# Sixteen first dots ahead of the indexer, the last gathered quarters behind the output product, and head 0's score tables first

## The chip, the cores and the metric

One core of one Trainium2 chip runs the whole kernel. The metric is the device time of one execution in microseconds, as the median of three runs. The profile shows the engines of that core: TensorE (PE), VectorE (DVE), ScalarE (ACT), GpSimd (POOL), SyncE (SP), and 16 DMA engines.

## The reference, cut to what matters

The input is one sequence of 512 tokens of width 1024, in fp32. A mixer (a gated recurrence and a sparse attention whose keys an indexer selects) gives a new `x`. Behind it stands a retrieval of single-neuron experts, and this change is about that retrieval:

```python
def peer_ffn(h, wq, subkeys, u, vtab):
    qry = (hf @ wq).reshape(T, PEER_HEADS, 2, PEER_DKEY // 2)
    sc = jnp.einsum('thpd,hpnd->thpn', qry, subkeys)
    s1, i1 = lax.top_k(sc[:, :, 0], 16)
    s2, i2 = lax.top_k(sc[:, :, 1], 16)
    cand = s1[..., :, None] + s2[..., None, :]        # 256 sums
    cidx = i1[..., :, None] * 128 + i2[..., None, :]
    top_s, pos = lax.top_k(cand, 16)
    eidx = take_along_axis(cidx, pos)
    gates = softmax(top_s)
    a = gelu(einsum('td,thkd->thk', xb, u[eb]))
    return einsum('thk,thkd->td', gb * a, vtab[eb])
```

Each token has 8 heads, and each head picks 16 experts. A row of `u` and a row of `v` (1024 floats each) belong to each expert. For 128 tokens one such row per token is 0.5 MB.

## The kernel before, in words

The tokens are four blocks of 128. **Block 0** has its mixer, its queries and its routing first. Its 128 `u` rows per token and 128 `v` rows per token are then gathered and used beside the indexer and the attention of blocks 1 to 3. **Blocks 1 to 3** come together behind the output product: queries, score tables, 24 heads (3 blocks of 8) of routing, gathers, dots and weighted sums.

**Rows of block 0.** POOL issues the gathers in the fixed order `FIRST_ROWS` (L221 to L226): for each quarter q (four rows of a head) four `u` rows, and from q = 6 on also the four `v` rows of quarter q - 6. A ring of 13 buffers (`RING0`) holds them, so gather number N waits until number N - 13 has been used (`slot_empty`, L649). DVE uses a `u` row in `dot0` (L1719). `go_on(rows)` (L1704) does the next dots, and at fixed rows also a part of the routing of the head after the next (`find0` parts 0 to 6, `weigh0`, `weights0`). `go_on` is called with 8 rows right behind the routing of heads 0 and 1 (L1788), with one row per round of `select` (16 rounds per block, L1642), two rows per attention head (L1610), one per product of the branches (L1803, L1809), and one per piece of the output product while rows are left (L1825).

PE uses a `v` row in `add_quarter` (L1203). It stands in `hook(q)` (L1220), which adds the `v` quarter q - 7. At q = 4u + 2 the hook spreads the weights of head u - 1 first (L1199), and at 4u + 3 it turns the numbers of head u + 1. The table `BESIDE` (L109 to L131) says where each hook q (a letter `q`) and each product of a branch gate (a letter `g`) stands in PE's and ACT's programs: "first" and "second" behind the index products of blocks 1 and 2, then ("head", b, h) in the attention, ("select", n) beside the selection for block 3, ("ya", j), ("yb", j), ("out", n), ("query", j). 39 hooks are placed, so the last (q = 38) adds `v` quarter 31.

**Queries.** PE makes 16 query products (`query(j)`, 8 matmuls of 384 columns). ACT copies each one to SBUF, and PE then makes the score table j from that copy (L1370 to L1374). Query j + 1 stands ahead of table j, so the copy of query j runs beside query j + 1. DVE's `route(0)` needs the tables 0 and 1, and `route(1)` needs 2 and 3.

**Gathers of blocks 1 to 3.** POOL takes over the expert numbers of a head when all 32 steps of its routing are done (`take_numbers`, L693), and the last of these steps makes the numbers. It gathers the `u` rows of heads 0 and 1 into 8 buffers, then their `v` rows: 8 without a wait, and from number 8 on behind the last query (L719) and the last use of block 0's rows. The other 22 heads gather `u` and `v` together, 1 MB per row, into 12 pair buffers. Gather m waits until pair m - 12 has been added by PE (L733).

**Weights.** A unit is two rows. DVE makes the two dots, ACT the Gelu, DVE the product with the gates (`weights`, L1883), ACT two diagonal matrices (L1031), PE adds the rows (`add_row`, L1380). DVE and ACT make the weights of unit n - 1 behind the dots of unit n. `finish_first` (L1893) closes block 0 on DVE. It stands behind the 32 dots of heads 0 and 1 and the last table.

Of the kernel before, what the change touches and what calls it, by code (L numbers as in the profile page):

```python
# [5 lines left out]
def hybrid_hgrn2_dsa_peer_kernel(  # L6
# [5 lines left out]
    ALU = mybir.AluOpType  # L12
# [101 lines left out]
    beside("first", "qqqqggggqgqgg")  # L114
    beside("second", "qgqgqgqgg")
# [3 lines left out]
    for n in range(4):  # L119
        beside(("select", n), "gq")  # L120
    for h in (1, 3, 5, 7):
        beside(("head", 3, h), "q")
# [4 lines left out]
    for n in range(4):  # L127
        beside(("out", n), "q")
    for j in range(5):
        beside(("query", j), "q")  # L130
# [83 lines left out]
    plan(("qry", 0), "A")  # L214
    for j in range(16):
        if j + 1 < 16:
            plan(("qry", j + 1), "A")
        plan(("sc", j), "A")
        plan_beside(("query", j))
# [8 lines left out]
    LAST = NG * PH  # L228
    UNITS = [(head, (2 * p, 2 * p + 1)) for head in range(2, LAST) for p in range(PK // 2)]
    UNITS[-SINGLE // 2:] = [(LAST - 1, (k,)) for k in range(PK - SINGLE, PK)]  # L230

# [21 lines left out]
    with ctx:  # L253
# [366 lines left out]
        def _(pool):  # L620
# [72 lines left out]
            def take_numbers(head):  # L693
                now = idx_now[:, head % 2 * PK:(head % 2 + 1) * PK]
                pool.wait_ge(route_step, (head + 1) * ROUTE_STEPS)
# [41 lines left out]
        def _(act):  # L737
# [280 lines left out]
            take_q(0)  # L1018
            for j in range(16):
                if j + 1 < 16:  # L1020
                    take_q(j + 1)
                if j in (3, 5):
                    gates_exp(PH + j // 2)
# [6 lines left out]
                beside(("query", j))  # L1030
# [22 lines left out]
            for n, (head, ks) in enumerate(UNITS):  # L1053
# [3 lines left out]
                if n:  # L1057
                    diagonals(n - 1)
                if ks[-1] == 11 and head + AHEAD < LAST:
                    gates_exp(head + PH + 1 + AHEAD)  # L1060
            diagonals(len(UNITS) - 1)

        @block.tensor
        def _(pe):
# [299 lines left out]
            query(0)  # L1364
            pe.wait_ge(sk_in, 16)
            for j in range(16):
                if j + 1 < 16:
                    query(j + 1)
# [6 lines left out]
                beside(("query", j))  # L1375
# [23 lines left out]
        def _(dve):  # L1399
# [388 lines left out]
            go_on(8)  # L1788
# [23 lines left out]
            for n in range(4):  # L1812
                for b in LATER:
# [11 lines left out]
                    if row_now[0] < PK * PH:  # L1825
                        go_on(1)
            weights0(PH - 1)
            for b in LATER:
                h2_block(b, x2[:, b - 1, :], h2[:, b - 1, :])

# [11 lines left out]
            def route_part(head, part):  # L1842
# [19 lines left out]
                if part == 3:  # L1862
                    step_(V.tensor_scalar(s.part_u, s.pos, PK - 1, None, ALU.bitwise_and))
                    key_of(step_, s, 1)
                    dve.wait_ge(route_x, head + (PH + 1))
# [4 lines left out]
                    step_(V.scalar_tensor_tensor(out=ei[:, head * PK:(head + 1) * PK], in0=s.number[:, 0, :],  # L1870
# [120 lines left out]
```

## Time and profile before

| | us |
|---|---|
| median of 3 runs (1882.41 to 1889.58) | 1883.09 |
| the profiled execution | 1885.19 |
| its span | 1883.5 |
| PE busy | 1529.9 |
| DVE busy | 1258.9 |
| POOL busy | 779.2 |
| ACT busy | 422.2 |

The profiled execution lasts 1.7 us longer than its span and 2.1 us longer than the median. Roughly, the span has these stretches: to 396 us the mixer of block 0 and its routing, to 665 us the indexer and attention of blocks 1 and 2 and the selection for block 3, to 715 us the attention of block 3, to 820 us the branch and output products, to 940 us queries and tables, to 1883 us the gathered rows of blocks 1 to 3. The whole-span shares say little here, because each of these stretches waits for something else. The views to read are the timelines of single engines with the idle time before each instruction, and the chain that ended last.

### The profile page before, as it was taken

The numbers are of one execution on the slowest core, as the hardware profiler recorded it, in microseconds if no ns is written. First come the engines' busy times: TensorE is split into PE (matmuls) and PEld (weight loads), VectorE is DVE, ScalarE is ACT, GpSimd is POOL, SyncE is SP. The second block draws the span as 40 slices with busy tenths as digits, with TensorE's granted clock in tenths as the row PEclk, the third lists the DMA queues.
The fourth block names the chain that finished last, engine by engine and source line by source line (L and its number), as shares of the span: only waits on it lengthen the run. The fifth ranks groups of instructions, "written<-read, shape, count | busy, mean of one in ns | idle before, by whom it ended". The sixth has DMA issues, their size and how long they took to land.

```text
span 1883.5 us, 15346 instructions
## 1 busy us (share of the span) xinstructions
PE 1529.9 (81%) x4780; PEld 744.5 (40%) x4780; DVE 1258.9 (67%) x3089; ACT 422.2 (22%) x1044; POOL 779.2 (41%) x721
## 2 busy tenths in 40 slices
PE   5999889897768579999999777777777677777777
PEld 2544654753334235665643332232233223323232
DVE  5456322569867966636757777777777777777754
ACT  2105422112122023021232222222222222222211
POOL 1000000343667747634765444444444454444441
PEclk8999989898868779989999999999999999999999
DMA  9852224686888959966999999999999999999995
GB/s 356 301 183 89 90 112 181 247 323 209 322 326 309 404 212 381 412 265 240 400 383 422 422 421 421 422 421 422 420 422 422 421 421 418 406 423 401 422 417 243
DMA packets 121907, 637.18 MB, mean 338 GB/s; under 512 B 15457, under 2 KB 15585, under 8 KB 72161
## 3 DMA queue, kind: packets, MB, share of 16 engines
q0 software_dynamic: 96768, 536.91, 71.0%
q1 hardware_dynamic: 25058, 99.29, 13.8%
q8 instruction: 38, 0.62, 0.1%
q14 instruction: 43, 0.35, 0.0%
HBM read 634.06 MB, written 2.10 MB: 338 GB/s over the span
## 4 chain that ended last, share of the span: by engine, by line
PE 40%; DMA 35%; DVE 17%; issue 3%; POOL 2%; ACT 2%; SPq 1%; DVEq 0%; ACTq 0%; POOLq 0%
PE PS L1079 20%; DMA WR<-in_peer_uv,idx_now 17%; PE PS L1384 12%; DMA MODS<-in_peer_uv,idx_now 9%; DMA FQ<-in_peer_uv,idx_now 4%; DVE WR L1725 3%; DVE WR L1880 2%; PE PS L1349 2%; DMA WR<-in_peer_u,AI 2%; PE PS L1213 2%; DVE VG L1641 1%; DVE selw L1640 1%; PE PS L1085 1%; DMA WR<-in_w_packed 1%; POOL WR L679 1%
## 5 line engine op out<-in xcount | busy, mean ns | idle before, releaser
L1384 PE MATMUL PS<-WR,SM 128*128 128x512 f32 x1056 | 499.6, 622 | 141.0 <-ACT SM L1032 140.9
L1880 DVE CUSTOM_DVE_ANT_0 WR<-WR,HT 128x1024 f32<-128x1024 f32 x264 | 320.6, 1225 | 151.3 <-DMA WR<-in_peer_uv,idx_now 139.3
L701 POOL DMA_INDIRECT WR<-in_peer_uv,idx_now x232 | 269.0, 1160 | 311.3 <-PE PS L1384 295.1
L1384 PEld LDWEIGHTS PS<-WR,SM 128*128 128x128 f32 x1056 | 200.4, 197 | 438.0 <-issue 221.0
L664 POOL DMA_INDIRECT WR<-in_peer_u,AI x119 | 133.6, 1122 | 234.4 <-DVE onorm L1691 118.8
L1055 ACT ACTIVATE aw<-aw 128x2 f32<-128x2 f32 x177 | 36.0, 203 | 689.4 <-DVE aw L1880 689.4
L1079 PE MATMUL PS<-HT,WR 128*128 128x384 f32 (+1 forms) x464 | 175.9, 540 | 3.9 <-DVE SM L1581 3.7
L1725 DVE CUSTOM_DVE_ANT_0 WR<-WR,MODS 128x1024 f32<-128x1024 f32 x119 | 145.0, 1224 | 39.1 <-DMA WR<-in_peer_u,AI 36.3
L679 POOL DMA_INDIRECT WR<-in_peer_v,idx_now x118 | 129.7, 1099 | 86.5 <-PE PS L1213 33.8
L1384 PE MATMUL PS<-FQ,SM 128*128 128x512 f32 x240 | 111.7, 609 | 27.3 <-ACT SM L1032 27.3
L1032 ACT ACTIVATE SM<-ident,aw 128x128 f32<-128x128 f32 x384 | 130.0, 386 | 16.6 <-PE PS L1384 12.1
L1079 PE MATMUL PS<-WR,HT 128*128 128x512 f32 (+1 forms) x320 | 128.3, 561 | 0.0
L1079 PEld LDWEIGHTS PS<-HT,WR 128*128 128x128 f32 x464 | 91.6, 199 | 88.1 <-issue 51.2
L1384 PE MATMUL PS<-XR,SM 128*128 128x512 f32 x120 | 65.3, 670 | 45.7 <-ACT SM L1032 45.7
L701 POOL DMA_INDIRECT FQ<-in_peer_uv,idx_now x60 | 72.4, 1207 | 66.4 <-PE PS L1384 62.0
L1079 PE MATMUL PS<-FQ,WR 128*128 128x384 f32 x256 | 88.5, 501 | 0.7 <-ACT FQ L749 0.7
L1079 PEld LDWEIGHTS PS<-WR,HT 128*128 128x128 f32 x320 | 61.4, 194 | 62.9 <-issue 61.0
L1880 DVE CUSTOM_DVE_ANT_0 FQ<-FQ,HT 128x1024 f32<-128x1024 f32 x60 | 72.5, 1224 | 18.6 <-DMA FQ<-in_peer_uv,idx_now 17.4
L1384 PEld LDWEIGHTS PS<-FQ,SM 128*128 128x128 f32 x240 | 44.5, 192 | 93.1 <-issue 47.4
L632 POOL MEMSET SM<- 128x512 f32 x1 | 0.5, 524 | 194.6 <-PE PS L1085 194.6
L1079 PEld LDWEIGHTS PS<-FQ,WR 128*128 128x128 f32 x256 | 48.8, 196 | 36.7 <-issue 6.9
L1880 DVE CUSTOM_DVE_ANT_0 MODS<-MODS,HT 128x1024 f32<-128x1024 f32 x30 | 36.8, 1225 | 34.8 <-DMA MODS<-in_peer_uv,idx_now 34.8
(323 smaller groups left out, 2067.3 us busy)
## 6 DMA issues: line engine op xcount, KB each, us to landing
WR<-in_w_packed SPq DMA_DIRECT2D x31, 1024.0 KB, 7.9
WR<-in_w_in SPq DMA_DIRECT2D x4, 4096.0 KB, 13.6
XR<-in_w_ada SPq DMA_DIRECT2D x16, 1024.0 KB, 5.2
WR<-in_w_ada SPq DMA_DIRECT2D x4, 2048.0 KB, 13.3
WR<-in_w_out SPq DMA_DIRECT2D x1, 4096.0 KB, 13.6
WR<-in_peer_uv,idx_now POOLq DMA_INDIRECT x232, 18.3
WR<-in_w_in SPq DMA_DIRECT2D x1, 3072.0 KB, 12.3
FQ<-in_w_packed SPq DMA_DIRECT2D x3, 1024.0 KB, 7.1
```

Source lines behind the costliest of these rows:

```text
L664: pool.indirect_dma_start(row0(number), None, peer_u[0], bass.IndirectOffsetOnAxis(ap=ei0[:, head * PK + k:head * PK + k + 1], axis=0))\
L679: pool.indirect_dma_start(row0(number), None, peer_v[0], bass.IndirectOffsetOnAxis(ap=now[:, g:g + 1], axis=0))\
L701: pool.indirect_dma_start(at, None, table[0], bass.IndirectOffsetOnAxis(ap=index, axis=0)).then_inc(arrived, 16)
L1032: nc.scalar.activation(diag[:, k, :], ident[:, :], ACT.Copy, scale=aw[:, 2 * PK + k:2 * PK + k + 1]).then_inc(diag_ready, 1)
L1055: nc.scalar.activation(aw[:, PK + ks[0]:PK + ks[-1] + 1], aw[:, ks[0]:ks[-1] + 1], ACT.Gelu)\
L1079: ins = nc.tensor.matmul(ps[:, 0:n], lhsT, rhs, start=i == 0, stop=i == len(parts) - 1)
L1085: last = nc.tensor.transpose(ps[:, i * P:(i + 1) * P], a, ident[:, :])
L1213: last = nc.tensor.matmul(sums[q, h, :], spread[head % 2 if head != 6 else 2][:, 32 * g:32 * g + 32], row0(m)[:, 512 * h:512 * h + 512], s ...
L1349: last = nc.tensor.matmul(ps[:, 0:256], m1[:, k, (b - 1) * P:b * P], w[:, k, :], start=k == 0, stop=k == KD - 1)
L1384: last = nc.tensor.matmul(sums_of(head // PH)[:, h, :], diag[:, k, :], v[:, 512 * h:512 * h + 512], start=head % PH == 0 and k == 0, stop= ...
L1725: V.tensor_tensor_reduce(row0(number), row0(number), h2_0, 1.0, 0.0, ALU.mult, ALU.add, products0[head % 2][:, k:k + 1]).then_inc(u0_used, 1)
L1880: V.tensor_tensor_reduce(u, u, h2[:, head // PH, :], 1.0, 0.0, ALU.mult, ALU.add, products[:, k:k + 1]).then_inc(u_used, 1)
```

## The change

- Behind the routing of heads 0 and 1, 16 rows are dotted at once, not 8. All later calls of `go_on` are left as they are, and so the eight in the output product fall away.
- The hooks move forward: 12 instead of 10 stand in "first" and "second", 5 instead of 4 beside the selection of block 3, 3 instead of 4 in the attention of block 3, and 7 instead of 4 in the output product. Four of these stand behind its last part. None is left beside the queries (before: 5).
- Two queries are made first. Then table j comes, and query j + 1 behind it.
- The numbers of a head are made ahead of its gate softmax, and POOL takes them at step 29 of 32.
- `finish_first` stands behind the three `h2_block` calls and ahead of `route(0)`.
- `PROMPT = len(UNITS)`: in every unit the weights follow the unit's own dots on DVE, and the diagonals follow the unit's own Gelu on ACT.

```diff
-    beside("first", "qqqqggggqgqgg")
-    beside("second", "qgqgqgqgg")
+    beside("first", "qqqqggqgqgqgg")
+    beside("second", "gqgqgqgqggq")
...
-    for n in range(4):
-        beside(("select", n), "gq")
-    for h in (1, 3, 5, 7):
+    for n, what in enumerate(("gq", "gq", "gq", "gqq")):
+        beside(("select", n), what)
+    for h in (2, 4, 6):
         beside(("head", 3, h), "q")
...
-    for n in range(4):
-        beside(("out", n), "q")
-    for j in range(5):
-        beside(("query", j), "q")
+    for n, what in enumerate(("q", "q", "q", "qqqq")):
+        beside(("out", n), what)
...
+    NUMBERS_AT = ROUTE_STEPS - 3
...
+    PROMPT = len(UNITS)
...
-                pool.wait_ge(route_step, (head + 1) * ROUTE_STEPS)
+                pool.wait_ge(route_step, head * ROUTE_STEPS + NUMBERS_AT)
...
-                if n:
+                if 0 < n <= len(UNITS) - PROMPT:
                     diagonals(n - 1)
+                if n >= len(UNITS) - PROMPT:
+                    diagonals(n)
...
             query(0)
+            query(1)
             pe.wait_ge(sk_in, 16)
             for j in range(16):
-                if j + 1 < 16:
-                    query(j + 1)
                 fill_read(pe, ("qry", j))
...
                 done(last)
-                beside(("query", j))
+                if 0 < j < 15:
+                    query(j + 1)
...
-            go_on(8)
+            go_on(16)
...
-                    if row_now[0] < PK * PH:
-                        go_on(1)
-            weights0(PH - 1)
+                if n == 0:
+                    weights0(PH - 1)
             for b in LATER:
                 h2_block(b, x2[:, b - 1, :], h2[:, b - 1, :])
+            dve.wait_ge(v0_used, PK * PH)
+            for h in range(2):
+                cols = slice(512 * h, 512 * h + 512)
+                V.tensor_tensor(closing[:, cols], mods[:, 5, cols], sums[:, h, :], ALU.mult).then_inc(sums0_read, 1)
+                dve.wait_ge(sums0_read, h + 1)
+                V.tensor_tensor(x2_0[:, cols], x2_0[:, cols], closing[:, cols], ALU.add).then_inc(y0_ready, 1)
+            dve.wait_ge(y0_ready, 2)
...
             fill_read(dve, ("sc", 15))
-            finish_first()
...
-                if n:
+                if 0 < n <= len(UNITS) - PROMPT:
                     weights(2 + n - 1, *UNITS[n - 1])
+                if n >= len(UNITS) - PROMPT:
+                    weights(2 + n, head, ks)
```

## Rows read from the trace of the kernel before

**Rows 1.** The chain that ended last, in order: start, length, what.

```profile
943.69 63.62 PE PS L1384 x144
1007.57 12.90 DMA MODS<-in_peer_uv,idx_now
```

**Rows 2.** Busy time by stretch: width, each engine, granted clock, DMA share, GB/s.

```profile
830.00:840.00 10.00, 9.31 (x23) 5.28 (x22) 0.00 (x0) 1.20 (x2) 0.00 (x0) 0.62 0.17 67
...
970.00:980.00 10.00, 10.00 (x24) 4.37 (x23) 0.74 (x4) 3.58 (x5) 6.95 (x9) 1.00 0.91 314
```

**Rows 3.** DVE's timeline around its wait for the indexer (idle before it, releaser).

```profile
379.75 1.23 DVE L1725 CUSTOM_DVE_ANT_0 WR<-WR,MODS 128x1024 f32<-128x1024 f32 x1
...
396.62 0.35 DVE L1624 TENSOR_SCALAR VG<-VG,iw 128x256 f32<-128x256 f32 x1 [15.64 <-ACT VG L864]
```

**Rows 4.** DVE's timeline in the selection for block 2: four of its dots.

```profile
450.33 1.23 DVE L1725 CUSTOM_DVE_ANT_0 WR<-WR,MODS 128x1024 f32<-128x1024 f32 x1
...
464.24 1.23 DVE L1725 CUSTOM_DVE_ANT_0 WR<-WR,MODS 128x1024 f32<-128x1024 f32 x1
...
467.31 1.23 DVE L1725 CUSTOM_DVE_ANT_0 WR<-WR,MODS 128x1024 f32<-128x1024 f32 x1
...
469.71 1.23 DVE L1725 CUSTOM_DVE_ANT_0 WR<-WR,MODS 128x1024 f32<-128x1024 f32 x1
```

**Rows 5.** PE's timeline: the first hook of block 0 that adds rows.

```profile
452.73 1.92 PE L1213 MATMUL PS<-WR,SM 128*32 128x512 f32 x16
```

**Rows 6.** Attention of block 1: POOL's timeline, a `u` gather behind a hook.

```profile
511.21 0.94 POOL L664 DMA_INDIRECT WR<-in_peer_u,AI  x1 [11.39 <-PE PS L1213]
```

**Rows 7.** The same stretch on DVE: three of the four dots that wait for gathers.

```profile
516.18 1.26 DVE L1725 CUSTOM_DVE_ANT_0 WR<-WR,MODS 128x1024 f32<-128x1024 f32 x1 [1.83 <-DMA WR<-in_peer_u,AI]
...
527.22 1.23 DVE L1725 CUSTOM_DVE_ANT_0 WR<-WR,MODS 128x1024 f32<-128x1024 f32 x1 [5.43 <-DMA WR<-in_peer_u,AI]
...
537.42 1.23 DVE L1725 CUSTOM_DVE_ANT_0 WR<-WR,MODS 128x1024 f32<-128x1024 f32 x1 [3.96 <-DMA WR<-in_peer_u,AI]
```

**Rows 8.** PE's timeline where the attention of block 3 begins.

```profile
665.27 2.08 PE L1187 MATMUL PS<-VG 128*128 128x512 f32 x2 [20.35 <-DVE VG L1645]
```

**Rows 9.** DVE's timeline in the attention of block 3: its longest wait for a gather.

```profile
698.74 1.23 DVE L1725 CUSTOM_DVE_ANT_0 XR<-XR,MODS 128x1024 f32<-128x1024 f32 x1 [6.16 <-DMA XR<-in_peer_u,AI]
```

**Rows 10.** PE's timeline: output product, its hooks, and the first two queries.

```profile
773.88 7.61 PE L1349 MATMUL PS<-WR,XR 128*128 128x256 f32 x34 [1.50 <-DVE XR L1808]
...
807.10 1.92 PE L1213 MATMUL PS<-WR,AI 128*32 128x512 f32 x16
...
819.51 0.62 PE L1213 MATMUL PS<-WR,AI 128*32 128x512 f32 x1
...
829.11 1.97 PE L1085 MATMUL PS<-ident,HT 128*128 128x128 f32 x8 [0.69 <-DVE HT L1777]
831.77 13.47 PE L1079 MATMUL PS<-FQ,WR 128*128 128x384 f32 x32 [0.69 <-ACT FQ L749]
```

**Rows 11.** POOL's timeline: a `v` gather behind the hook of 819.51.

```profile
821.68 1.62 POOL L679 DMA_INDIRECT WR<-in_peer_v,idx_now  x1 [7.75 <-PE PS L1213]
```

**Rows 12.** PE's timeline in the query stage: a query and the next one.

```profile
886.00 5.33 PE L1079 MATMUL PS<-FQ,WR 128*128 128x384 f32 x16
...
891.83 5.33 PE L1079 MATMUL PS<-FQ,WR 128*128 128x384 f32 x16
```

**Rows 13.** ACT's timeline: the copy of the query of 886.00, and Gelu of head 0.

```profile
891.42 0.49 ACT L749 ACTIVATE T<-PS 128x384 f32<-128x384 f32 x1 [4.67 <-PE PS L1079]
...
941.44 0.22 ACT L1037 ACTIVATE aw<-aw 128x16 f32<-128x16 f32 x1
```

**Rows 14.** DVE's timeline behind `finish_first`: the weights of head 0.

```profile
942.94 0.17 DVE L1886 TENSOR_TENSOR aw<-aw,T 128x16 f32<-128x16 f32 x1
```

**Rows 15.** The end, on ACT: diagonals of the last full unit.

```profile
1870.49 0.68 ACT L1032 ACTIVATE SM<-ident,aw 128x128 f32<-128x128 f32 x2
```

**Rows 16.** The end, on PE: the last row is added.

```profile
1877.16 1.88 PE L1384 MATMUL PS<-MODS,SM 128*128 128x512 f32 x4
```

More of the change, by code:

```diff
@@ L214, in hybrid_hgrn2_dsa_peer_kernel @@
     plan(("qry", 0), "A")
+    plan(("qry", 1), "A")
     for j in range(16):
-        if j + 1 < 16:
+        plan(("sc", j), "A")
+        if 0 < j < 15:
             plan(("qry", j + 1), "A")
-        plan(("sc", j), "A")
-        plan_beside(("query", j))
     FIRST_ROWS = []
@@ L1018, in _ @@
             take_q(0)
+            take_q(1)
             for j in range(16):
[L1020 to L1023, printed above, removed]
                 k = fills[("sc", j)]
@@ L1029, in _ @@
                                      ps[:, 1:3, :], ACT.Copy).then_inc(act_read, 1)
-                beside(("query", j))
+                if 0 < j < 15:
+                    take_q(j + 1)
+                if j in (3, 5):
+                    gates_exp(PH + j // 2)
             def diagonal(head, k):
@@ L1056, in _ @@
                  .then_inc(gelu_ready, 1)
-                if n:
+                if 0 < n <= len(UNITS) - PROMPT:
                     diagonals(n - 1)
+                if n >= len(UNITS) - PROMPT:
+                    diagonals(n)
                 if ks[-1] == 11 and head + AHEAD < LAST:
                     gates_exp(head + PH + 1 + AHEAD)
-            diagonals(len(UNITS) - 1)
         @block.tensor
@@ L1364, in _ @@
             query(0)
+            query(1)
             pe.wait_ge(sk_in, 16)
             for j in range(16):
-                if j + 1 < 16:
-                    query(j + 1)
                 fill_read(pe, ("qry", j))
@@ L1374, in _ @@
                 done(last)
-                beside(("query", j))
+                if 0 < j < 15:
+                    query(j + 1)
             pe.wait_ge(act_read, read_by_then(len(reader) - 1, "A"))
@@ L1864, in route_part @@
                     key_of(step_, s, 1)
+                    step_(V.scalar_tensor_tensor(out=ei[:, head * PK:(head + 1) * PK], in0=s.number[:, 0, :],
+                                                 scalar=float(NKEYS), in1=s.number[:, 1, :], op0=ALU.mult,
+                                                 op1=ALU.add))
+                    assert route_steps[0] == head * ROUTE_STEPS + NUMBERS_AT
                     dve.wait_ge(route_x, head + (PH + 1))
@@ L1869, in route_part @@
                                           ALU.mult))
-                    step_(V.scalar_tensor_tensor(out=ei[:, head * PK:(head + 1) * PK], in0=s.number[:, 0, :],
-                                                 scalar=float(NKEYS), in1=s.number[:, 1, :], op0=ALU.mult,
-                                                 op1=ALU.add))
             def route(head):
@@ L1891, in _ @@
                 route(n)
-            def finish_first():
-                dve.wait_ge(v0_used, PK * PH)
-                for h in range(2):
-                    cols = slice(512 * h, 512 * h + 512)
-                    V.tensor_tensor(closing[:, cols], mods[:, 5, cols], sums[:, h, :], ALU.mult)\
-                     .then_inc(sums0_read, 1)
-                    dve.wait_ge(sums0_read, h + 1)
-                    V.tensor_tensor(x2_0[:, cols], x2_0[:, cols], closing[:, cols], ALU.add).then_inc(y0_ready, 1)
-                dve.wait_ge(y0_ready, 2)
             def finish(b):
@@ L1938, in _ @@
                     route_part(head + AHEAD, ks[-1] // 4)
-            weights(2 + len(UNITS) - 1, *UNITS[-1])
             finish(NG - 1)
```

## The prediction

> **What bounds the kernel now.** I read the chain of waits first, from its end backwards. From 1007.57 on it is a row of gathers, one behind the other: the DMA queues are full, and the rest of the time is bytes. Ahead of that stands PE, 63.62 us without a break from 943.69 on, adding the first 36 rows [rows 1]. The stretches show which of the two holds the other: between 970 and 980 the DMA engines moved only 314 GB/s while PE was busy all the time [rows 2], since POOL's gathers wait there until PE has used their buffers. So the start of PE's adds, which I call A (943.69), moves the end one for one. Whatever brings gathers forward ahead of A is worth nothing by itself. Going back from A, PE works through queries and tables from 831.77 on [rows 10, 12]. PE has work nearly all the time back to about 715, and there the attention of block 3 begins with a PE that had waited 20.35 us for DVE's selection [rows 8]. From there back to 396.62 DVE is late, and at 396.62 it has itself just waited 15.64 us for the indexer [rows 3]. So the sum has three parts: DVE up to the attention of block 3, PE from there to A, and the tail behind the last gather.
>
> **Part 1: up to the end of the output product, at 819.51 [rows 10].**
>
> Eight more dots lie in the wait of 15.64 us. With their rows there they need 8 x 1.2 = 9.6 us. The dot at 379.75 is row 7 and dots came 1.28 apart [rows 3], so row 15 would be there at about 390. Two weight loads of 1 MB share the DMA, 2.5 us each at 415 GB/s, which makes it 395. Cost 0, at most 1.5.
>
> The same step moves routing work on DVE. All later `go_on` calls come eight rows earlier in the order, so the selection for block 1 now holds `find0` parts 4 to 6 and `weigh0` of one head more. In the selection for block 2 four rounds with parts 4, 5, 6 and none take 13.91 us (450.33 to 464.24), a round with `weigh0` takes 3.07 and one without anything 2.40 [rows 4]. That is 13.91 - 4 x 2.40 + 0.67 = 5.0 us. It comes off the branch products, where PE is the late one, and goes onto DVE's path: **+5.0**.
>
> Quarter 8 of the `u` rows may be gathered only behind hook 7, the first that adds rows. In the trace it stands at 452.73 [rows 5], two index steps and a gate product behind the start of block 2's index sums on DVE. Before, DVE came to quarter 8 some 25 us later. Now quarter 8 opens the selection for block 2. Hook 7 still has a gate product ahead of it and would end at about 458. A gather lands 4.97 us after its issue at best (511.21 to 516.18 [rows 6, 7]), so row 33 comes at 463, where DVE wants it at 458. The next quarter adds up to a microsecond, or 5 if its gathers take 8 us: **+5.5**, bounds 0 and 15.
>
> In the attention of block 1 DVE waits for gathers at least 11.2 us (1.83, 5.43 and 3.96 [rows 7]), because hook 10 comes late and POOL sits 11.39 us in front of it [rows 6]. The new order has the same distance between hooks and rows, but the routing parts of a whole head now lie between the rows and fill some of it: **-5**, bounds -9 and 0.
>
> In the attention of block 3 the longest such wait is 6.16 us [rows 9]. Five hooks now stand in the selection ahead, in PE's 20.35 us of slack [rows 8], and hooks at heads 2, 4, 6 are two heads ahead of their rows. No hook is left behind the last head, which saves one quarter of 1.92 us [rows 10] or more. Against that, seven more microseconds of `find0` come ahead of the last head's maximum: **-4.5**, bounds -9 and +2.
>
> PE's wait of 1.50 us for DVE's gated product [rows 10] and a shorter one before it go, since DVE has less routing there: **-2.5**, bounds -2.5 and 0. The branch and output products up to 819.51 hold seven hooks before and after. Sum of part 1: **-1.5**.
>
> **Part 2: from 819.51 to A.** Call O the end of the output product. Before, query 0 starts at O + 12.3 (831.77 [rows 10]), because one hook and DVE's norm lie between. Now four hooks stand there, 1.92 each [rows 10]. The last one adds quarter 31, and three of its four rows reuse buffers of quarter 28, which the first of the four hooks has just added. POOL goes on 2.2 us after such a hook begins (821.68 against 819.51 [rows 10, 11]). The three issues, 0.94 to 1.62 us and a gap of 0.3 each, put the last one at O + 5.4. It lands 4.97 us later [rows 6, 7], or 12.90 in full queues [rows 1]. With two loads of 1 MB beside it I take 6.6, nearer the first. So the last hook runs from O + 12.0 to 13.9 and not at 5.8. 24 transposes (three times 1.97 at most, [rows 10]) and the last copy follow, and query 0 starts at O + 20.4: **+8.1**, bounds +3 and +14. DVE's norm covers only some 4 us of the hooks.
>
> The Trainium skill, "DMA: Bandwidth & Descriptors", section "Anatomy of one DMA — SWDGE (gpsimd) path", fits a gather as 2.0 us fixed and the bytes at 436 GB/s, an estimated 3.2 us for 0.5 MB. The trace's best is 4.97, so the trace decides; by the page the hook would come 3.4 us sooner.
>
> In the query stage five hooks (5 x 1.92) and one spread (two matmuls, half of the 1.88 us of four [rows 16]) go: -10.5. But from j = 2 on a table stands right behind its own query. Before, a query with a table took 5.83 us (886.00 to 891.83 [rows 12]), because the copy ran beside the next query. Now it is product 5.33, then 0.09 until ACT starts, its copy 0.49 [rows 12, 13], about 0.06 back, and the table's 0.67: 6.64. That is +0.81 for each of 14, +11.3. Together **+0.8**. So what the hooks give back, the waits take. Queued behind each waiting table are all later queries on PE, and behind them POOL's ninth `v` gather, so nothing hides these waits.
>
> `finish_first` leaves the place between Gelu (ends 941.66 [rows 13]) and the weights (942.94 [rows 14]): **-1.3**. In its new place it runs on DVE beside the first queries; it costs nothing, as route(0), queued behind it, waits for table 1 anyway. SP's write of block 0 goes out sooner with it, and that delays nothing. Early numbers and early tables bring the first gathers some 10 to 20 us forward. But the ninth `v` gather still waits for query 15, and PE's adds for table 15, so this is taken at **0**. Sum of part 2: **+7.6**.
>
> **Part 3: the tail.** The diagonals of the last full unit are made at 1870.49, behind the dots of the next row [rows 15]. With its own dots they could be made 1.6 us earlier, and PE would have no backlog when the last row is there. The last add, at 1877.16 [rows 16], could then stand at about 1874.1: **-3.0**, bounds -3.7 and 0. In the middle a unit costs DVE a wait for Gelu of some 0.4 us in 4.9, and a part of the routing is queued behind it. DVE has 67% of the span busy and the DMA queues are full, so that is 0. If DVE had no room left, it would be 0.4 us for each of 177 units at most.
>
> **Sum**: -1.5 + 7.6 - 3.0 = +3.1; I say +3.5 with the half microsecond that late rows may cost at 396. From the profiled 1885.19 that is 1888.7; from the median, 2.1 lower, **1886.6 us**: no change.
>
> **Rivals.**
>
> *Gathers stop being late* (faster). With eight rows in hand all waits of DVE for gathers go: the +5.5 becomes 0, -5 becomes -9, -4.5 becomes -9, and the last hook comes 4 us sooner. That is 18 us less, **1868**. For it: POOL sat in front of DVE's dots and of hooks for long. Against: rows are taken from hooks at the same distance. Chance 0.18.
>
> *Hooks become the chain* (slower). If DVE's lead runs into the hooks at every quarter of block 2's selection, PE's gate products (5.3 us each) and not DVE set its pace. The +5.5 becomes +15, and the gain in block 3's attention shrinks to 0. That is 14 us more, **1900**. It decides if row 33 lands later than 468. For it: hook 7 is bound to DVE's own index sums. Chance 0.22.
>
> *The lead is worth its length* (faster). If A is not the anchor, gathers that start 10 us sooner end 10 us sooner: **1873**. The 314 GB/s [rows 2] speak against it. Chance 0.06.
>
> *The clock falls in the query stage* (slower). Fourteen gaps of 0.8 us may leave PE partly at 1.2 GHz. Between 830 and 840 it had 0.62 of its clock granted [rows 2] behind waits. At 0.85 over 105 us that is 18 us more, **1905**. The Trainium skill, "TensorE: Matmul & The Clock Gate", section "A second HAM failure mode: psum-queue depth-cycling", tells of a kernel whose clock swings for short idle times between groups of matmuls. Against it: the low stretch stood behind a run of longer waits, of which 0.69 us was the shortest sort [rows 10], and a query of 5.33 us of full work lies between two gaps. Chance 0.05.
>
> **Chances and range.** The forecast keeps 0.49, with its own range 1878 to 1895. Over 0.5% is 9.4 us, about what a measurement of this kernel can tell from no change. Faster: 0.22 (both faster rivals and little else). Slower: 0.28 (both slower ones and the forecast's upper edge). The same: 0.50. The range goes from 1868 to 1901.
>
> **What would show it.** Right: DVE's wait for the indexer shrinks to some 6 us or less; a wait of about 5 us for a gather at the second dot of block 2's selection; 5 us more in block 1's selection; PE waits about 6 us ahead of the last hook behind the output product; queries 6.6 us apart; Gelu and weights of head 0 next to each other. Wrong: A earlier than 943; gathers without a pause from 860 on with an earlier end; queries still 5.8 us apart.

## The result, and the profile after

| | before | after |
|---|---|---|
| median of 5 runs each, us | 1883.44 (1882.41 to 1889.58) | 1904.11 (1896.3 to 1906.86) |
| the profiled execution, us | 1885.19 | 1904.11 |
| its span, us | 1883.5 | 1902.3 |

The changed kernel is slower: 1.0100 times the time before, 95% interval 1.0073 to 1.0126. I had forecast 1886.6 and a range up to 1901; the time lies above both.

The page of the changed kernel, its first lines (span; busy time of each engine; the granted clock in 40 slices):

```profile
span 1902.3 us, 15345 instructions
...
PE 1540.9 (81%) x4780; PEld 745.5 (39%) x4780; DVE 1273.1 (67%) x3089; ACT 440.0 (23%) x1043; POOL 756.1 (40%) x721
...
PEclk9999989997766969999999999999999999999999
```

The busy shares say as little as before. What says more is where three points of the path lie: O, the end of the output product; A, the start of PE's row adds; and the end. They come from PE's timelines; every kernel of this study is in the table, with its median and its ratio to the kernel before on the same chip.

| kernel | O | O to A | A | A to end | span | median | ratio, 95% interval |
|---|---|---|---|---|---|---|---|
| before | 819.6 | 124.1 | 943.7 | 939.8 | 1883.5 | 1883.4 | |
| after | 836.4 | 128.8 | 965.1 | 937.2 | 1902.3 | 1904.1 | 1.0100 (1.0073 to 1.0126) |
| e1 lead undone | 816.3 | 135.6 | 951.9 | 936.7 | 1888.6 | 1891.9 | 1.0041 (1.0024 to 1.0057) |
| e2 lead alone | 834.4 | 117.6 | 952.0 | 938.2 | 1890.2 | 1892.1 | 1.0030 (1.0016 to 1.0044) |
| e3 prompt alone | 816.8 | 123.2 | 940.0 | 936.9 | 1876.9 | 1881.8 | 0.9985 (0.9972 to 0.9998) |
| e4 queries ahead | 833.9 | 116.1 | 950.0 | 936.5 | 1886.5 | 1883.6 | 0.9994 (0.9978 to 1.0010) |
| e5 hook 7 early | 816.2 | 128.6 | 944.9 | 937.8 | 1882.7 | 1886.0 | 1.0007 (0.9992 to 1.0021) |
| e6 hooks early, queries ahead | 807.3 | 116.6 | 923.9 | 937.9 | 1861.8 | 1864.7 | 0.9889 (0.9872 to 0.9906) |
| e7 hooks early, 8 rows | 811.5 | 124.0 | 935.5 | 936.1 | 1871.6 | 1875.5 | 0.9952 (0.9937 to 0.9968) |
| e8 e6, three behind out | 809.0 | 109.4 | 918.4 | 937.3 | 1855.7 | 1858.1 | 0.9864 (0.9844 to 0.9884) |
| e9 hook 7 before its gate | 815.5 | 128.9 | 944.4 | 937.4 | 1881.8 | 1884.8 | 1.0001 (0.9987 to 1.0016) |
| e10 two repairs | 815.5 | 116.3 | 931.8 | 936.1 | 1867.9 | 1872.7 | 0.9931 (0.9911 to 0.9951) |
| e11 e7, hook 7 first | 812.8 | 123.6 | 936.4 | 936.7 | 1873.1 | 1874.4 | 0.9940 (0.9919 to 0.9961) |
| e12 gate and hook 7 ahead | 818.1 | 128.7 | 946.8 | 936.9 | 1883.7 | 1885.1 | 1.0005 (0.9990 to 1.0019) |

O, A and the span are each of one profiled execution. Up to O, e3 has the program of the kernel before, and its O is 2.8 us sooner, so a difference of 3 us at O can be the spread of single executions. One run of e5 (4582 us) and one of the kernel before on its chip (1911.5 us) are slow ones and are left out of the ratios.

Before to after, the 18.8 us of span are +16.8 up to O, +4.7 from O to A and -2.6 behind A.

**Up to O.** DVE's timeline of the changed kernel, the rows with the waits that matter (start, length, engine, line, operation, and in brackets the idle time before it and what ended it):

```profile
394.92 0.35 DVE L1627 TENSOR_SCALAR VG<-VG,iw 128x256 f32<-128x256 f32 x1 [1.25 <-ACT VG L865]
...
461.84 1.23 DVE L1728 CUSTOM_DVE_ANT_0 WR<-WR,MODS 128x1024 f32<-128x1024 f32 x1 [5.87 <-DMA WR<-in_peer_u,AI]
...
475.69 1.23 DVE L1728 CUSTOM_DVE_ANT_0 WR<-WR,MODS 128x1024 f32<-128x1024 f32 x1 [6.63 <-DMA WR<-in_peer_u,AI]
...
561.76 0.56 DVE L1602 TENSOR_REDUCE st<-PS 128x1 f32<-128x384 f32 x1 [2.80 <-PE PS L1190]
564.92 0.56 DVE L1602 TENSOR_REDUCE st<-PS 128x1 f32<-128x384 f32 x1 [2.60 <-PE PS L1190]
...
630.85 1.22 DVE L1728 CUSTOM_DVE_ANT_0 WR<-WR,MODS 128x1024 f32<-128x1024 f32 x1 [2.83 <-issue]
...
644.54 1.23 DVE L1728 CUSTOM_DVE_ANT_0 WR<-WR,MODS 128x1024 f32<-128x1024 f32 x1 [3.08 <-DMA WR<-in_peer_u,AI]
```

The first row answers to [rows 3]: the wait of 15.64 us for the indexer has shrunk to 1.25 and the eight dots lie in it. Then the block that I had put at 5.5 us: DVE waits 5.87 for row 33 and again 6.63 for row 36. The last two rows stand in the selection for block 3, where nothing waited before; for the first of them the profile names no releaser, so that it waits for its gather too is my reading.

PE's timeline of the changed kernel at the same place, and behind it POOL's:

```profile
447.88 7.60 PE L1082 MATMUL PS<-HT,WR 128*128 128x384 f32 x16 [17.16 <-ACT VG L865]
455.42 1.92 PE L1216 MATMUL PS<-WR,SM 128*32 128x512 f32 x16
...
474.41 3.64 PE L1216 MATMUL PS<-WR,SM 128*32 128x512 f32 x16 [4.28 <-DMA WR<-in_peer_v,idx_now]
```

```profile
437.74 0.94 POOL L665 DMA_INDIRECT WR<-in_peer_u,AI  x1 [2.44 <-DVE cs L1728]
457.60 0.94 POOL L665 DMA_INDIRECT WR<-in_peer_u,AI  x1 [18.91 <-PE PS L1216]
...
466.67 0.94 POOL L665 DMA_INDIRECT WR<-in_peer_u,AI  x1 [0.30 <-issue]
```

455.42 is hook 7 and answers to [rows 5]. In front of it stands a gate product that waited 17.16 us, and its releaser is not a weight or an operand but ACT's reading of an index product. POOL meanwhile sat 18.91 us in front of row 33's gather. The chain that ended last goes through exactly these (start, length, what):

```profile
446.74 0.43 DVE VG L1627
...
447.25 0.50 ACT VG L865
...
447.88 7.60 PE PS L1082 x16
455.49 1.98 PE PS L1216 x16
457.46 0.13 issue
457.60 0.94 POOL WR L665
...
465.42 0.94 POOL WR L680
466.36 0.30 issue
466.67 8.89 DMA WR<-in_peer_u,AI
```

It reads: DVE's first index sum for block 2, ACT's relu that it releases, the gate product that takes the bank, hook 7, seven gathers one behind the other on POOL, and then the gather of row 36, which needs 8.89 us.

**From O to A.** PE's timeline of the changed kernel, the rows that answer to [rows 10, 12]:

```profile
825.72 10.63 PE L1352 MATMUL PS<-WR,XR 128*128 128x256 f32 x48
...
848.50 3.49 PE L1216 MATMUL PS<-WR,VG 128*32 128x512 f32 x16 [6.87 <-DMA WR<-in_peer_v,idx_now]
...
855.71 10.59 PE L1082 MATMUL PS<-FQ,WR 128*128 128x384 f32 x32 [0.95 <-ACT FQ L750]
...
867.64 5.33 PE L1082 MATMUL PS<-FQ,WR 128*128 128x384 f32 x16
873.61 0.94 PE L1374 MATMUL PS<-SM,T 128*128 128x128 f32 x6 [0.64 <-ACT T L750]
874.38 5.33 PE L1082 MATMUL PS<-FQ,WR 128*128 128x384 f32 x16
...
965.11 10.11 PE L1387 MATMUL PS<-WR,SM 128*128 128x512 f32 x16 [2.97 <-ACT SM L1034]
```

The last of the four hooks waits 6.87 us for the gather of quarter 31, query 0 starts at O + 19.4, and the queries follow each other 6.74 us apart, each table behind a wait of 0.64. The stretches (columns as in [rows 2]) show that the clock had no part in this last one. They are, in the changed kernel, the attentions of blocks 1 and 2 and the query stage:

```profile
517.00:562.00 45.00, 35.10 (x145) 17.28 (x146) 35.80 (x102) 10.38 (x30) 29.98 (x30) 0.69 0.88 320
562.00:626.00 64.00, 55.38 (x194) 25.26 (x194) 42.70 (x110) 16.57 (x38) 32.11 (x31) 0.68 0.69 252
...
860.00:965.00 105.00, 93.17 (x340) 55.78 (x338) 60.75 (x151) 20.09 (x55) 49.06 (x46) 1.00 0.71 271
```

And before, the same two attentions:

```profile
501.00:551.00 50.00, 35.46 (x148) 16.72 (x148) 36.15 (x103) 10.27 (x30) 31.30 (x29) 0.70 0.83 310
551.00:608.00 57.00, 49.38 (x195) 23.75 (x196) 41.65 (x107) 16.15 (x38) 35.53 (x33) 0.79 0.81 289
```

In block 1's attention the granted clock is as before (0.69 against 0.70). In block 2's it fell from 0.79 to 0.68, and PE is busy 6.0 us longer with the same work (55.38 us for 194 matmuls, before 49.38 for 195).

**Behind A** ACT makes the last row's diagonal and PE adds it:

```profile
1895.28 0.40 ACT L1034 ACTIVATE SM<-ident,aw 128x128 f32<-128x128 f32 x1 [0.23 <-DVE aw L1896]
```

```profile
1896.06 1.88 PE L1387 MATMUL PS<-MODS,SM 128*128 128x512 f32 x4
```

From A to the start of the last add it is 931.0 us, against 933.5 before [rows 1, 16].

### The profile page after: what moved, and what is told of

It reads as the page before. It is cut to its first block, busy times and chain, and to the rows that moved or that the text cites. A ratio compares the mean times of both kernels' runs of the same rounds, so it can differ in the third digit from the quotient of the medians.

```text
span 1902.3 us, 15345 instructions
## 1 busy us (share of the span) xinstructions
PE 1540.9 (81%) x4780; PEld 745.5 (39%) x4780; DVE 1273.1 (67%) x3089; ACT 440.0 (23%) x1043; POOL 756.1 (40%) x721
## 4 chain that ended last, share of the span: by engine, by line
PE 42%; DMA 30%; DVE 19%; issue 3%; ACT 3%; POOL 2%; SPq 1%; DVEq 0%; ACTq 0%; POOLq 0%
PE PS L1082 21%; DMA WR<-in_peer_uv,idx_now 18%; PE PS L1387 12%; DMA MODS<-in_peer_uv,idx_now 6%; DMA FQ<-in_peer_uv,idx_now 4%; DVE WR L1728 3%; DVE WR L1890 2%; PE PS L1352 2%; PE PS L1216 2%; DMA WR<-in_peer_u,AI 1%; DVE VG L1644 1%; PE PS L1088 1%; DVE selw L1643 1%; POOL WR L680 1%; PE PS L1190 1%
## 5 line engine op out<-in xcount | busy, mean ns | idle before, releaser
L665 POOL DMA_INDIRECT WR<-in_peer_u,AI x119 | 127.6, 1072 | 217.0 <-DVE onorm L1694 118.7
L680 POOL DMA_INDIRECT WR<-in_peer_v,idx_now x118 | 125.6, 1064 | 81.7 <-issue 28.7
L1387 PE MATMUL PS<-FQ,SM 128*128 128x512 f32 x240 | 120.0, 647 | 43.3 <-ACT SM L1034 43.3
L702 POOL DMA_INDIRECT FQ<-in_peer_uv,idx_now x60 | 60.2, 1004 | 90.6 <-PE PS L1387 88.8
L1387 PE MATMUL PS<-XR,SM 128*128 128x512 f32 x120 | 58.6, 610 | 22.5 <-ACT SM L1034 22.4
L1896 DVE TENSOR_TENSOR aw<-aw,T 128x2 f32<-128x2 f32 (+2 forms) x179 | 29.4, 164 | 60.3 <-ACT aw L1057 47.7
```

The source lines that it names most:

```text
L665: pool.indirect_dma_start(row0(number), None, peer_u[0], bass.IndirectOffsetOnAxis(ap=ei0[:, head * PK + k:head * PK + k + 1], axis=0))\
L680: pool.indirect_dma_start(row0(number), None, peer_v[0], bass.IndirectOffsetOnAxis(ap=now[:, g:g + 1], axis=0))\
L702: pool.indirect_dma_start(at, None, table[0], bass.IndirectOffsetOnAxis(ap=index, axis=0)).then_inc(arrived, 16)
L1387: last = nc.tensor.matmul(sums_of(head // PH)[:, h, :], diag[:, k, :], v[:, 512 * h:512 * h + 512], start=head % PH == 0 and k == 0, stop= ...
L1896: V.tensor_tensor(aw[:, 2 * PK + ks[0]:2 * PK + ks[-1] + 1], aw[:, PK + ks[0]:PK + ks[-1] + 1], gates[:, head * PK + ks[0]:head * PK + ks[ ...
```

## The experiments

**e1: the lead undone.** 8 rows at once, the hooks of the kernel before, and block 0 closed behind the last table again; all else as changed.

```diff
-    beside("first", "qqqqggqgqgqgg")
-    beside("second", "gqgqgqgqggq")
+    beside("first", "qqqqggggqgqgg")
+    beside("second", "qgqgqgqgg")
...
                 done(last)
+                beside(("query", j))
                 if 0 < j < 15:
                     query(j + 1)
...
-            go_on(16)
+            go_on(8)
...
```

> The changed kernel with its first part undone: 8 rows ahead of the indexer, the hooks where they were, with one quarter beside each of the output product's four columns and five beside queries, block 0 closed behind the last table. Queries and tables by turns, early numbers and prompt weights stay. Theory 'the lead': the 20.7 us of the changed kernel come from the stretch up to the output product (+16.8 at its end), so here that end falls back to 819 to 820; the lock step of queries and tables costs at most its 11.3 us, less where hooks fill the gaps, and the tail gives 2 to 3 back: 1883 to 1891. Theory 'the query stage': what costs is the lock step and the four quarters in a row, and the lead only moves waits about: 1895 or more.

Measured 1891.9, a microsecond over what the first theory allowed. O is at 816.3, so the late O does come from the lead and its hooks. But O to A is 135.6, against 123.2 in e3, which differs from it by the order of the queries and the early numbers. So the lock step, in which each table waits for the copy of the query just made, costs 12.4 us, and the hooks fill nothing of it.

**e2: the lead alone.**

```diff
-    beside("second", "qgqgqgqgg")
+    beside("second", "gqgqgqgqggq")
...
-            go_on(8)
+            go_on(16)
...
+                if n == 0:
+                    weights0(PH - 1)
```

> The kernel before with the lead alone: 16 rows ahead of the indexer, the hooks up to the output product where the changed kernel has them, head 7's weights behind the output product's first columns; the output product keeps one quarter per column, and three quarters (instead of five) stand beside queries. Queries stay one ahead of their tables. Theory 'the lead': the end of the output product comes 16 to 17 us late as in the changed kernel, two hooks fewer beside the queries give 3.8 back: 1895 to 1898. Theory 'the query stage': within 3 us of the kernel before, 1881 to 1887.

Measured 1892.1. O is at 834.4, 14.8 late, near the 16 to 17 of the first theory; the time lies under its 1895, because of that and because O to A is 6.5 shorter and not 3.8. The second theory is out.

**e3: prompt weights alone.**

```diff
-                if n:
-                    diagonals(n - 1)
+                diagonals(n)
...
-                if n:
-                    weights(2 + n - 1, *UNITS[n - 1])
+                weights(2 + n, head, ks)
```

> The kernel before with prompt weights alone: each unit's weights and diagonals follow its own dots. Theory 'shorter tail': 3.0 us less, 1880.4, with the middle of the last stage unchanged (DMA full). Rival: each of 177 units makes DVE wait some 0.4 us for Gelu, gathers are issued later, and the tail's gain is lost: 1883 or more.

Measured 1881.8, a ratio of 0.9985 with an interval just below 1. A to the end is 936.9. In the 12 kernels with prompt weights that stretch is 936.1 to 937.9, mean 937.0; in the two without it is 939.8 and 938.2. The tail gives about 2 us, and no loss in the middle shows. The 3 us that I had expected aren't excluded: the interval of the ratio stands for a gain of 0.4 to 5.3 us.

**e4: queries ahead of their tables again**, all else as changed.

```diff
-            query(1)
             pe.wait_ge(sk_in, 16)
             for j in range(16):
+                if j + 1 < 16:
+                    query(j + 1)
                 fill_read(pe, ("qry", j))
...
-                if 0 < j < 15:
-                    query(j + 1)
```

> The changed kernel with the old order of queries and tables (query j+1 ahead of table j), all else kept. If the start of PE's row adds moves the end one for one, the queries fall back from 6.74 to about 5.8 us apart and the 14 gaps of 0.6 to 0.8 us are worth 8 to 11 us: 1893 to 1896. If the gathers hold the end whatever PE does there: 1902 to 1905.

Measured 1883.6, lower than either case, with 15.8 us less span. O to A fell by 12.7. The rest of the median's 20.5 is O (2.5 sooner), A to end (0.7), and the distance of the one profiled execution from the median. Its queries on PE's timeline, no wait between them:

```profile
875.97 5.33 PE L1082 MATMUL PS<-FQ,WR 128*128 128x384 f32 x16
881.13 0.83 PE L1375 MATMUL PS<-SM,T 128*128 128x128 f32 x6
881.80 5.33 PE L1082 MATMUL PS<-FQ,WR 128*128 128x384 f32 x16
```

They are 5.83 apart, as before [rows 12].

**e5: hook 7 ahead of block 2's index products.** With its letter gone from "second", the hooks 8 to 11 also stand one gate product sooner there.

```diff
-    beside("first", "qqqqggqgqgqgg")
-    beside("second", "gqgqgqgqggq")
+    beside("first", "qqqqggqgqgqggq")
+    beside("second", "gqgqgqggqg")
```

> The changed kernel with one hook moved: hook 7, the first that adds rows, stands at the end of the hooks ahead of block 2's index sums instead of behind them and a gate product; one gate product takes no new place otherwise. Theory 'hook 7 is bound to DVE's index sums': POOL's gather of row 33 is issued some 15 us sooner, the DVE waits for rows 33 and 36 (5.87 and 6.63 us) go, PE's 17.16 us in front of the second group shrink, and the end of the output product and the kernel come 8 to 12 us sooner: 1892 to 1896. Rival 'rounds of hooks': the next hook in the old place becomes the late one, row 36 or 40 waits as long, and less than 4 us come back: 1900 to 1904.

Measured 1886.0: 18 us, about twice what I expected, and O at 816.2, 20.1 sooner. The direction of the first theory holds, its size does not. e5 can't say which of the things hook 7 was moved past had held it, nor by itself what the four later hooks gave; e9 moves hook 7 alone and comes to the same time.

**e6: all hooks as early as the rows let them** (on e4).

```diff
+    beside("first", "qqqqggqgqgqggq")
+    beside("second", "qgqgqggqgg")
     for b in (1, 2):
-        for h in (1, 3, 5, 7):
+        for h in (0, 2, 4, 6):
...
-    for n, what in enumerate(("gq", "gq", "gq", "gqq")):
+    for n, what in enumerate(('qg', 'qg', 'qg', 'gq')):
...
-    for h in (2, 4, 6):
+    for h in (0, 2, 4, 6):
```

> The version with the queries ahead of their tables (1883.6), and every hook from 7 to 24 as early as DVE's rows allow: 7 ahead of block 2's index sums, 8 to 11 one gate product sooner behind them, those beside heads at heads 0, 2, 4, 6 instead of 1, 3, 5, 7, those of the selection for block 3 ahead of their gate products, none left over at its end. If the lead's loss up to the output product (833.9 against 819.5) is late hooks alone, its end falls to 815 to 822 and the time to 1866 to 1872. If it is PE's load and clock in the two attentions (DVE waits 16.6 us for scores there, 7.1 before), those waits stay or grow, since hooks then stand ahead of later heads all the same: 1876 to 1882.

Measured 1864.7, better than the first case. O is at 807.3, 12 us sooner than before the change. PE's scores are still late for DVE in the attentions, but for 11.1 us and not 19.0 (from 380 to 720).

**e7: the same early hooks with 8 rows** (on e3).

```diff
-        for h in (1, 3, 5, 7):
+        for h in (0, 2, 4, 6):
...
-        beside(("select", n), "gq")
-    for h in (1, 3, 5, 7):
+        beside(("select", n), 'qg')
+    for h in (0, 2, 4, 6):
```

> The kernel before with prompt weights (1881.75) and with its hooks as early as the lead of 8 rows lets them be: those beside heads at heads 0, 2, 4, 6 of blocks 1 to 3, those of the selection for block 3 ahead of their gate products. Hook 7 stays behind block 2's index sums: it needs row 26, which only block 2's selection reaches. It tells what early hooks give without the lead. Theory 'the lead pays only through hook 7': DVE's 11 us of waits for gathers in block 1's attention and 6 us in block 3's shrink, 6 to 10 us come back: 1872 to 1876, and the 16-row version with early hooks (1864.65) stays 8 or more ahead, by the indexer's wait that its 8 more dots fill. Rival 'early hooks are everything': 1863 to 1868, with no need of the lead.

Measured 1875.5: early hooks give 5.2 us at O without the eight more rows. The 16 rows with early hooks stay 10.8 us ahead, 4.3 of it at O and 7.4 between O and A, where e7 still has five hooks beside queries.

**e8: three hooks behind the output product instead of four** (on e6).

```diff
-    for n, what in enumerate(("q", "q", "q", "qqqq")):
+    for n, what in enumerate(('q', 'qq', 'q', 'qqq')):
```

> The version with early hooks and queries ahead (1864.65), with one of its four hooks behind the output product moved ahead: one, two, one and three quarters beside the four columns. There the last hook waited 6.75 us for a gather that can only be issued behind the first of the four, and DVE's norm was long done. With that hook one column earlier the wait goes, the three left (5.8 us) lie beside DVE's norm (about 9 us), and 1.9 are added ahead: the start of the row adds and the end come 4.7 us sooner, 1860. Rival: the gather comes late from full queues anyway, so that the wait stays: 1864 to 1867.

Measured 1858.1, 6.5 less. PE's timeline of e6, the last hook:

```profile
819.29 3.64 PE L1218 MATMUL PS<-WR,VG 128*32 128x512 f32 x16 [6.75 <-DMA WR<-in_peer_v,idx_now]
```

And of e8, two hooks in one row without a wait, then PE waiting for DVE's norm, then query 0:

```profile
810.28 4.03 PE L1218 MATMUL PS<-WR,VG 128*32 128x512 f32 x33
814.24 1.09 PE L1090 MATMUL PS<-ident,HT 128*128 128x128 f32 x8
...
818.15 1.09 PE L1090 MATMUL PS<-ident,HT 128*128 128x128 f32 x8 [1.56 <-DVE HT L1782]
819.98 12.28 PE L1084 MATMUL PS<-FQ,WR 128*128 128x384 f32 x32 [0.74 <-ACT FQ L752]
```

Query 0 starts at O + 11.0. This is the fastest kernel of the study, 0.9864 of the time before.

**e9: hook 7 and its gate product exchanged**, both still behind the index products.

```diff
-    beside("second", "gqgqgqgqggq")
+    beside("second", "qggqgqgqggq")
```

> The changed kernel with hook 7 and the gate product ahead of it exchanged; both stay behind block 2's index sums. It tells the two causes of the late row 33 apart. If each microsecond of hook 7 counts once, it comes 5.4 us sooner (at 450) and so does the end: 1898 to 1899. If a late start of POOL's row of gathers is carried through the whole block because POOL cannot catch up, the gain is the 5.4 us and more, 8 to 10: 1894 to 1896. If only a place ahead of the index sums helps, since the next hooks are late all the same: 1902 to 1905.

Measured 1884.8, far below all three cases. PE's timeline of e9, and then POOL's:

```profile
427.81 2.85 PE L1084 MATMUL PS<-AI 64*128 64x384 f32 x16
430.59 1.93 PE L1218 MATMUL PS<-WR,SM 128*32 128x512 f32 x16
447.89 0.58 PE L1202 MATMUL PS<-gqk,onorm 128*128 128x16 f32 x2 [15.37 <-ACT VG L867]
```

```profile
438.98 0.94 POOL L667 DMA_INDIRECT WR<-in_peer_u,AI  x1 [0.30 <-issue]
...
449.76 0.94 POOL L667 DMA_INDIRECT WR<-in_peer_u,AI  x1 [0.31 <-issue]
463.07 0.94 POOL L667 DMA_INDIRECT WR<-in_peer_u,AI  x1 [12.37 <-PE PS L1218]
```

Hook 7 adds its rows at 430.59, right behind the 16 index matmuls, 24.8 us sooner than in the changed kernel, and 16 us before DVE even begins its index sums. Only what follows it, the small number product of `turn`, waits for ACT. POOL now waits 12.37 us for hook 8 instead, but DVE waits only 1.10 us for a gather in block 2's selection. So all my expectations had the wrong cause: hook 7 was never bound to the index sums. It was queued behind a product that needed a bank.

**e10: two repairs**, that of e9 and that of e4.

```diff
-    beside("second", "gqgqgqgqggq")
+    beside("second", "qggqgqgqggq")
...
+                if j + 1 < 16:
+                    query(j + 1)
```

> The changed kernel with two repairs: hook 7 ahead of the first gate product, as alone (1884.8, and it added its rows at 430.59 there), and queries ahead of their tables, as alone (1883.6). If the two losses stand one behind the other on the path, as the account says (18 to 20 us up to the output product, 12.7 between it and the row adds), both come back: 1869 to 1873. If they overlap, that is if the start of the gathers takes over as the bound once one of them is gone: 1878 or more.

Measured 1872.7, with O at 815.5 and O to A 116.3. The two losses stand one behind the other and both come back. How much each is worth varies: the exchange gives 19.3 us from the changed kernel to e9 and 10.9 from e4 to e10 by the medians, though 20.5 and 18.6 by the spans, as e4's profiled execution lay 4.6 us above its median. With no gate product or row moved any further, the change as meant is 0.7% faster than the kernel before.

**e11: hook 7 first with 8 rows** (on e7).

```diff
-    beside("second", "qgqgqgqgg")
+    beside("second", "qqggqgqgg")
```

> The version with 8 rows ahead and early hooks (1875.45), with hook 7 ahead of its gate product too. With 8 rows its number product has to wait for row 26, which the selection for block 2 dots some 6 us in, and the gate products behind it wait as well; but rows are added without a bank of PSUM, right behind hook 6. If POOL's wait for hook 7 costs this version as it does the changed kernel, DVE's waits for gathers in block 1's attention (9 to 11 us before) go and 6 to 9 us come back: 1866 to 1869. If with 8 rows DVE comes to quarter 8 so much later that hook 7 is early enough, as before (0.41 us of such waits in block 2's selection): 1873 to 1877.

Measured 1874.4, no different from e7. PE's timeline shows why the exchange can't help there:

```profile
443.53 2.05 PE L1199 MATMUL PS<-tri,AI 128*128 128x512 f32 x2 [7.86 <-ACT VG L864]
447.19 3.64 PE L1211 MATMUL PS<-WR,SM 128*32 128x512 f32 x16 [1.62 <-ACT SM L749]
```

With 8 rows hook 6 stands behind the index products as well, and its spread product needs a bank itself. Hook 7 comes at 447 and not at 431.

**e12: gate product and hook 7 in their old order, both ahead of the index products.** Hook 8 then stands right behind the index products, and the hooks 8 to 11 all have one gate product less ahead of them.

```diff
-    beside("first", "qqqqggqgqgqgg")
-    beside("second", "gqgqgqgqggq")
+    beside("first", "qqqqggqgqgqgggq")
+    beside("second", "qgqgqggqg")
```

> The changed kernel with the pair of gate product and hook 7 in its old order, but both moved ahead of block 2's index products. It tells apart what holds hook 7 back. If it is the PSUM bank that the gate product has to wait for, since all banks hold index products that ACT reads at DVE's pace, the pair runs at about 425 to 433 without a wait, and the time is that of the exchange, 1883 to 1886. If any gate product in front of hook 7 costs (5.4 us of PE and the gathers' rhythm behind it), 1896 to 1904.

Measured 1885.1, as the bank theory says. On PE's timeline hook 7 runs without a wait, with a gate product in front of it (the last 16 of the matmuls before it), and the wait for ACT falls on the next gate product, behind hook 8:

```profile
423.52 11.77 PE L1084 MATMUL PS<-HT,WR 128*128 128x384 f32 x36
435.22 1.92 PE L1218 MATMUL PS<-WR,SM 128*32 128x512 f32 x16
...
437.40 2.85 PE L1084 MATMUL PS<-AI 64*128 64x384 f32 x16
...
450.13 7.56 PE L1084 MATMUL PS<-HT,WR 128*128 128x384 f32 x16 [7.37 <-ACT VG L867]
```

## Why the prediction was wrong, step by step

**Part 1, forecast -1.5, measured +16.8.** By stretches of DVE, with the marks that my steps used (its first index sum of blocks 1 and 2, its first maximum in each attention, and O):

| stretch | before | after | measured | forecast |
|---|---|---|---|---|
| to block 1's index sums | 396.6 | 394.9 | -1.7 | 0 |
| block 1's selection | 46.9 | 51.8 | +5.0 | +5.0 |
| block 2's selection | 57.7 | 70.0 | +12.3 | +5.5 |
| block 1's attention | 49.4 | 45.0 | -4.4 | -5 |
| block 2's attention and block 3's selection | 116.8 | 129.0 | +12.2 | 0 |
| block 3's attention to O | 152.2 | 145.6 | -6.6 | -7.0 |

Four of the six held within 2 us. Two failed.

The first failed step is the +5.5. Its sentence "hook 7 still has a gate product ahead of it and would end at about 458" was right: it ended at 457.3. Row 33 came at 461.8 where I had 463. Mis-sized was what I tied to it, "the next quarter adds up to a microsecond, or 5". Row 36 cost 6.63, because seven gathers stand on POOL between hook 7 and it (457.60 to 466.67) and its own then took 8.89 us. Nor did I ask what hook 7's late place was made of. I read it as two index steps and a gate product. In truth the gate product had no free bank. The program gives six PSUM banks in turn to its products (`BANKS = 6`), so a product waits until the one six places ahead of it has been read. Here that is one of the eight index products of block 2, and ACT empties them only as DVE adds them up. Hook 7 writes to the sums of block 0, which own the other two banks, and PE takes its products in the order in which they stand. e9 and e12 show it from both sides, and the exchange of two letters gives back 20.9 us at O. The Trainium skill, "PSUM — Partial Sum Buffer", section "Engine vs sequencer instructions", says that matmuls start and complete in program order; by that rule a hook that needs no bank still waits with the product ahead of it, and the rows at 447.88 and 455.42 agree.

The second failed step is the one that isn't in the sum: the attention of block 2 and the selection for block 3, taken as unchanged. They lost 12.2 us, more than any step that I did price. In the selection it is 5.9 us of waits (630.85 and 644.54). In the attention DVE waits more for PE's scores (18.0 us from 395 to 700, before 7.1), PE had 0.68 of its clock where it had 0.79 before, and POOL stood still twice, 10.6 and 13.1 us, before only once, 10.5. With hook 7 exchanged (e9) the same stretch takes 124.6 us, and its attention has 0.80 of the clock; with all hooks early and the queries ahead (e6) it takes 117.8. So about a third came down from hook 7, and most of the rest goes with the other hooks. Which of them, those beside heads or those of the selection, no run separates, nor how the loss in the attention divides between late gathers and the lower clock.

**The slower rival** was nearest, with 1900, but not by its mechanism. Its point of decision, row 33 later than 468, did not come: it landed at 461.8. And PE's gate products did not set the pace of the selection; at 474.41 PE itself waited 4.28 us for a `v` row. The pace was set by POOL's row of gathers, started 19 us late. Its other half, that the gain in block 3's attention shrinks to 0, is refuted too (-6.6).

**Part 2, forecast +7.6, measured +4.7.** Query 0 came at O + 19.4 (forecast 20.4), a wait of 6.87 ahead of the last hook (about 6), queries 6.74 apart (6.64). From query 0 to A I had -0.5 and it was -2.5. The lock step, the largest term, was +11.3 by my sum and is 12.4 to 12.7 by three pairs: after and e4, e1 and e3, e9 and e10. All of it is lost time, as e10 shows: without it the same kernel is 12.1 us faster by its median.

**Part 3, forecast -3.0, measured -2.6** in the profiled pair and about -2 over all kernels.

**A as the anchor** held in all fourteen kernels. A moves from 918 to 965 and the time behind it stays within 936.1 and 939.8. "The lead is worth its length" is refuted most plainly by e1: its first gather for blocks 1 to 3 is issued at 865.55, 8.0 us sooner than before (873.59), its A is 8.2 later, and its end 5.1 later. "The clock falls in the query stage" is refuted by the stretch from 860 to 965, granted 1.00. The Trainium skill, "TensorE: Matmul & The Clock Gate", section "A second HAM failure mode: psum-queue depth-cycling", tells of a clock that swings at short idle times between groups of matmuls; here 14 idle times of 0.64 us, each behind a query of 5.33, left it at its full level.

**"Gathers stop being late"**, the faster rival, comes nearest to what the change could have been. It gave 1868; e10, with two edits, has 1872.7, and e6, with all hooks early, 1864.7. But both have the old order of the queries, which is worth 12 us; with the new order, on which the rival was reckoned, the repaired hook 7 (e9) gives 1884.8. And in e10 DVE still waits 8.5 us for gathers (395 to 700; before 19.7). I gave it 0.18 and argued against it from the distance between hooks and rows, without asking whether a hook stands behind something that has nothing to do with it.

**The signs** that I had named for being right all came: DVE's wait for the indexer fell to 1.25 us, row 33 cost 5.87, block 1's selection 5.0 more, the last hook waited 6.87, the queries stood 6.74 apart, and the weights of head 0 followed its Gelu by 0.1 us. The time still lay outside the range, because the signs looked only at steps that I had priced: 12.2 us were lost in a stretch where I had named none, and 6.63 at row 36, which had none either.

## What to carry to other kernels

When a consumer is given its data earlier, look at what its producer is queued behind, letter by letter, in the order written out by hand. An accumulation that needs no new bank must not stand behind a product that does while another engine holds all banks; here that was two letters and 19 us. Where several transfers are issued one behind the other, a late start can be paid again at the next batch, as rows 33 and 36 paid it, so price the batches behind the first as well. Name a sign for the stretches that you take as unchanged, too. A ping-pong of two engines costs its gap at every step even at full clock: keep one product in hand.

## What the runs showed of the hardware

A gather of 128 rows of 4 KB was in use 4.2 us after its issue (457.60 to 461.84), sooner than the 4.97 that I had taken for the best, and one issued behind seven others took 8.89. The estimate of 3.2 us from the Trainium skill, "DMA: Bandwidth & Descriptors", section "Anatomy of one DMA — SWDGE (gpsimd) path", stays below both. In the attention of block 2 TensorE's granted clock was 0.79 before, 0.68 in the changed kernel and, from 548 to 608 of e9, 0.80 with hook 7 exchanged, for the same work. It doesn't simply follow the gathers: with all hooks early (e6) it is 0.74 in that window. The row of e9:

```profile
548.00:608.00 60.00, 49.76 (x194) 22.98 (x193) 42.77 (x110) 16.24 (x38) 36.76 (x34) 0.80 0.79 292
```
